# Expert stage of a hybrid block in 32-row blocks, computed expert order, four column groups per accumulation

## The diff under test

Blocks have 32 rows. The tokens of a block are gathered as 128 rows of 256 elements (four quarters of a token beside each other), so that two 128x128 transposes turn them and one copy evacuates them; the modulation has moved to VectorE in the mixer stage. Gate and up are one accumulation over four column groups of 32 (gate columns 0 to 255, 256 to 511, up columns 0 to 255, 256 to 511), and the down product is one over four groups of 256 output columns. The halves are gone: each block has one silu, one product, one pair of hidden transposes, one copy. Weight rows are laid out in pieces of 4 KB for w1 and w3. The planner ranks the experts by their number of blocks and puts them in a fixed pattern of ranks (AHEAD) after experts 0 to 2; the weight loads read the expert's number from that order. Each block's output goes to its own 32 rows of y_d, in one transfer, and the part of y_d that may stay unwritten is cleared earlier.

```diff
-BLK = 64
+BLK = 32
+Q4 = P // BLK
+QW = D // Q4
 NE = 32
+SETS = 3
 MAX_BLOCKS = 2 * T // BLK + NE
 MAX_EXPERT = T // BLK
+AHEAD = [18, 20, 1, 14, 24, 4, 11, 27, 5, 21, 3, 19, 13, 7, 26, 2, 15, 10, 28, 8, 17, 0, 16, 12, 23, 9, 6, 22, 25]
...
             def load_gate_up(b, e):
-                sp.dma_start(W1[b], w1[0][e].rearrange("o (p k) f -> (o p) (k f)", p=P)).then_inc(w1_in[b], 16)
-                sp.dma_start(W3[b], w3[0][e].rearrange("o (p k) f -> (o p) (k f)", p=P)).then_inc(w3_in[b], 16)
+                for W, src, arrived_in in ((W1[b], w1, w1_in[b]), (W3[b], w3, w3_in[b])):
+                    sp.dma_start(W.rearrange("p (q r) -> p q r", q=Q4),
+                                 src[0][e].rearrange("o (q p c) f -> (o p) q (c f)", q=Q4, p=P)).then_inc(arrived_in, 16)
...
-            sp.wait_ge(rows_ready, 1)
-            for b in range(2):
-                sp.wait_ge(n2_out[b], 16 * NT // 2)
-
-
-            load_gate_up(2, slice(2, 3))
-            sp.wait_ge(w1_in[2], 16)
+            for dst, src, arrived_in, freed in (
+                    (late[0], w1, w1_in[2], ((n2_ready, NT),)),
+                    (late[1], w3, w3_in[2], ((t2_done, NT), (rt_done, NT - 1), (n2_out[0], 16 * NT // 2), (n2_out[1], 16 * NT // 2)))):
+                for signal, value in freed:
+                    sp.wait_ge(signal, value)
+                sp.dma_start(dst.rearrange("p (q r) -> p q r", q=Q4),
+                             src[0][2:3].rearrange("o (q p c) f -> (o p) q (c f)", q=Q4, p=P)).then_inc(arrived_in, 16)
+            sp.wait_ge(rt_done, NT)
             load_down(2, slice(2, 3))
-
-            def load_expert(b, e, turn):
-                last = sp.value_load(bendi[0:1, bass.ds(e - SETS, 1)], min_val=1, max_val=MAX_BLOCKS)
+            sp.wait_ge(plan_ready, 1)
+            sp.wait_ge(order_ready, 1)
+
+            def load_expert(b, p, turn):
+                e = sp.value_load(orderi[0:1, bass.ds(p, 1)], min_val=0, max_val=NE - 1)
+                last = sp.value_load(bendi[0:1, bass.ds(p - SETS, 1)], min_val=1, max_val=MAX_BLOCKS)
                 sp.wait_ge(w3_in[b - 1], turn * 16 + (16 if b else 0))
-                sp.wait_ge(gu_done[1], last)
+                sp.wait_ge(gu_done, last)
                 load_gate_up(b, bass.ds(e, 1))
...
             def gather():
                 nc.gpsimd.indirect_dma_start(
-                    out=xg[0:BLK, :], out_offset=None, in_=n2_d,
-                    in_offset=bass.IndirectOffsetOnAxis(ap=pick[0:BLK, 0:1], axis=0)).then_inc(xg_in, 16)
+                    out=xg, out_offset=None, in_=n2_d,
+                    in_offset=bass.IndirectOffsetOnAxis(ap=pick[:, 0:1], axis=0)).then_inc(xg_in, 16)
...
             def evac_block(count):
 
                 act.wait_ge(xg_t, count)
-                for k in range(KD):
-                    last = nc.scalar.activation(xT[:, k * BLK:(k + 1) * BLK], bank(0)[:, k * BLK:(k + 1) * BLK],
-                                                ACT.Identity, bias=modc[:, 3, k:k + 1], scale=modc[:, 4, k:k + 1])
-                last.then_inc(xT_evac, 1)
+                nc.scalar.activation(xT, bank(0)[:, 0:QW], ACT.Copy).then_inc(xT_evac, 1)
 
             nc.scalar.preload_act_table(ACT.Silu)
+            act.wait_ge(table_ready, 1)
+            act.wait_ge(order_ready, 1)
+            for dst, src in ((g2, ln2_g), (b2, ln2_b)):
+                act.dma_start(dst, src.broadcast_to([P, D])).then_inc(tail_rows, 16)
             evac_block(1)
-            act.wait_ge(rows_ready, 1)
+            act.wait_ge(plan_ready, 1)
             total = act.value_load(bendi[0:1, NE - 1:NE], min_val=1, max_val=MAX_BLOCKS)
             with act.Fori(0, total) as j:
-                row = act.value_load(row0i[0:1, bass.ds(j, 1)], min_val=0, max_val=2 * T)
-                for half in range(2):
-                    f = slice(half * 2 * P, (half + 1) * 2 * P)
-                    act.wait_ge(gu_done[half], j + 1)
-                    nc.scalar.activation(sl[BLK:P, f], bank(2 + half)[0:BLK, 0:2 * P], ACT.Silu).then_inc(silu_out, 1)
+                act.wait_ge(gu_done, j + 1)
+                nc.scalar.activation(sl[2 * BLK:P, :], bank(2)[0:2 * BLK, 0:QW], ACT.Silu).then_inc(silu_out, 1)
                 evac_block(j + 2)
                 act.wait_ge(y_scaled, j + 2)
-                for half in range(2):
-                    act.dma_start(y_d[bass.ds(row, BLK), half * HALF:(half + 1) * HALF],
-                                  yo[half * BLK:(half + 1) * BLK, :]).then_inc(y_out, 16)
+                act.dma_start(y_d[bass.ds(j * BLK, BLK), :].rearrange("r (q c) -> q r c", q=Q4),
+                              yo).then_inc(y_out, 16)
...
+            def modulated_norm(t):
+
+                src, r = x2[:, t, :], rbuf[t % 2]
+                V.bn_stats(stats[:, 1, 0:6], src[:, 0:512])
+                link(V.bn_stats(stats[:, 1, 6:12], src[:, 512:1024]))
+                V.bn_aggr(mv[:, 1, :], stats[:, 1, :]).then_inc(var_ready, 1)
+                n_norm[0] += 1
+                dve.wait_ge(var_ready, n_norm[0])
+                link(V.scalar_tensor_tensor(r, src, mv[:, 1, 0:1], sc2, ALU.subtract, ALU.mult))
+                dve.wait_ge(rstd_ready, n_norm[0])
+                V.scalar_tensor_tensor(r, r, rstd[:, 1, :], sh2, ALU.mult, ALU.add).then_inc(n2_ready, 1)
...
+            link(V.scalar_tensor_tensor(key, nblk, 64.0, tie, ALU.mult, ALU.add))
+            link(V.transpose(key_col, key))
+            link(V.tensor_tensor(above, key, key_col, ALU.is_gt))
+            link(V.tensor_reduce(spread[:, 0:1], above, AX.X, ALU.add))
+            link(V.tensor_scalar(at_place, place_rank, spread[:, 0:1], None, ALU.is_equal))
+            link(V.transpose(place_of, at_place))
+            link(V.tensor_tensor(own_col, place_of, nblk, ALU.mult))
+            link(V.tensor_reduce(spread[:, 1:2], own_col, AX.X, ALU.add))
+            row_of(spread[:, 1:2], own_row)
+            link(V.tensor_tensor_scan(bend, ones[:, 0:NE], own_row, 0.0, ALU.mult, ALU.add))
+            link(V.tensor_tensor(bstart, bend, own_row, ALU.subtract))
+            link(V.tensor_tensor(above, at_place, bstart, ALU.mult))
+            link(V.tensor_reduce(spread[:, 2:3], above, AX.X, ALU.add))
+            row_of(spread[:, 2:3], first)
...
             with dve.Fori(0, total) as j:
-                for half in range(2):
-                    f = slice(half * 2 * P, (half + 1) * 2 * P)
-                    dve.wait_ge(silu_out, j * 2 + 1 + half)
-                    V.tensor_tensor(hid[BLK:P, f], sl[BLK:P, f], bank(2 + half)[BLK:P, 0:2 * P], ALU.mult).then_inc(hid_ready[half], 1)
-                    dve.wait_ge(ht_done, j * 2 + 1 + half)
-                    V.tensor_copy(hidT[:, half * P:(half + 1) * P], bank(4 + half)[:, 0:P]).then_inc(ht_evac[half], 1)
+                dve.wait_ge(silu_out, j + 1)
+                V.tensor_tensor(hid[2 * BLK:P, :], sl[2 * BLK:P, :], bank(2)[2 * BLK:P, 0:QW], ALU.mult).then_inc(hid_ready, 1)
+                dve.wait_ge(ht_done, j + 1)
+                V.tensor_copy(hidT[:], bank(4)[:, 0:4 * BLK]).then_inc(ht_evac, 1)
                 dve.wait_ge(y_done, j + 1)
-                dve.wait_ge(y_out, j * 32 + 16)
-                V.tensor_tensor(yo, bank(6), gt2, ALU.mult).then_inc(y_scaled, 1)
-
-
-            dve.wait_ge(y_out, total * 32 + 16)
+                dve.wait_ge(y_out, j * 16 + 16)
+                V.tensor_tensor(yo, bank(6)[:, 0:QW], gt2, ALU.mult).then_inc(y_scaled, 1)
...
             def transpose_tokens():
-                v = xg[0:BLK, :].rearrange("p (d k) -> p k d", k=KD)
-                for k in range(KD):
-                    last = nc.tensor.transpose(bank(0)[:, k * BLK:(k + 1) * BLK], v[:, k, :], ident[0:BLK, 0:BLK])
+                v = xg.rearrange("p (m c) -> p c m", c=2)
+                for c in range(2):
+                    last = nc.tensor.transpose(bank(0)[:, c * P:(c + 1) * P], v[:, c, :], ident)
...
+            def transpose_hidden():
+                pe.wait_ge(hid_ready, gated)
+                pe.reg_add(gated, gated, 1)
+                for c in range(2):
+                    last = nc.tensor.transpose(bank(4)[:, c * 2 * BLK:(c + 1) * 2 * BLK], hid[2 * BLK:P, c * P:(c + 1) * P],
+                                               ident[2 * BLK:P, 2 * BLK:P])
...
-                    for half in range(2):
-                        if half:
-
-                            pe.wait_ge(xg_in, arrivals)
-                            pe.reg_add(arrivals, arrivals, 16)
-                            transpose_tokens()
-                        f = slice(half * 2 * P, (half + 1) * 2 * P)
-                        for k in range(KD):
-                            if half and k == KD // 2:
-                                transpose_hidden(0)
-                            x_k = xT[:, k * BLK:(k + 1) * BLK]
-                            M(bank(2 + half)[0:BLK, 0:2 * P], lhsT=x_k, rhs=w1v[:, k, f], start=(k == 0), stop=(k == KD - 1))
```

(147 more changed lines are left out.)

84 lines of the change are left out of this document (32 added, 52 removed).

## The computation

```python
# x: tokens after the mixer; h = layer_norm(x) * (1 + sc2) + sh2
g_logits = xt @ w_group + b_group            # 4 groups, the best one is taken
e_logits = (xt @ w_sub + b_sub)              # 8 experts of that group, top 2
weights = p_sel * softmax(top_v)
...
def expert_block(args):                      # w1, w3: 1024 x 512, w2: 512 x 1024
    xblk, e = args
    hid = jax.nn.silu(xblk @ w1[e]) * (xblk @ w3[e])
    return hid @ w2[e]
...
x = layer_norm(ALPHA * x + gt2 * ffn) * ln2_g + ln2_b
```

## Where the time went without the edit

| what | value |
|---|---|
| time, median of 3 runs (lowest, highest) | 1502.84 us (1500.63, 1508.67) |
| the profiled execution's span | 1505.2 us |
| PE busy | 1351.2 us (90%) |
| DVE, ACT, POOL busy | 610.4, 383.6, 91.2 us |
| expert stage: first tokens landed to last output written | 772 to 1446 us |
| silu activations (two per block) | 96, mean 375 ns |
| products of silu and up (two per block) | 96, mean 424 ns |
| weight transfers of 2 MB in the stage | 96, median 12.4 us to landing |
| HBM read | 276.7 MB |

### Its profile

The page is one execution under the profiler, slowest core; times in us unless marked ns, Lnnn a source line. Parts: engine busy times, 40 slices in busy tenths (PEclk is TensorE's granted clock), DMA queues, the critical chain, the costliest instruction groups (busy, mean ns, idle before and its releaser), DMA issues.

```text
span 1505.2 us, 19389 instructions
## 1 busy us (share of the span) xinstructions
PE 1351.2 (90%) x7122; PEld 749.4 (50%) x7123; DVE 610.4 (41%) x1335; ACT 383.6 (25%) x926; POOL 91.2 (6%) x137
## 2 busy tenths in 40 slices
PE   5899999999999987999669999999888877999964
PEld 3444555445555655455435555555444444555532
DVE  4564666526566565467761111111111111111128
ACT  1200122324433342123212222222111211222213
POOL 0000000000000000000000000000000000000034
PEclk9999999999999995999769999999989998999987
DMA  9954300200000041221647866949999999989354
GB/s 322 326 181 177 112 0 1 88 24 1 0 1 1 1 122 61 88 81 60 251 167 269 325 250 218 367 174 385 394 396 395 392 383 389 391 305 376 130 195 168
DMA packets 70285, 299.86 MB, mean 199 GB/s; under 512 B 9042, under 2 KB 10354, under 8 KB 61924
## 3 DMA queue, kind: packets, MB, share of 16 engines
q1 hardware_dynamic: 48208, 250.62, 43.9%
q10 hardware_dynamic: 15348, 25.35, 5.1%
q0 software_dynamic: 6688, 23.34, 4.7%
HBM read 276.73 MB, written 22.55 MB: 199 GB/s over the span
## 4 chain that ended last, share of the span: by engine, by line
PE 79%; DVE 9%; issue 5%; ACT 4%; DMA 2%; ACTq 1%; POOL 0%; POOLq 0%; DVEq 0%
PE ps L1510 24%; PE ps L1237 13%; PE ps L1522 9%; PE ps L1444 8%; PE ps L1369 4%; PE ps L1477 3%; PE ps L1313 3%; PE ps L1486 2%; PE ps L1264 2%; PE ps L1203 2%; DVE area L1108 1%; ACT area L664 1%; PE ps L1511 1%; PE ps L1290 1%; PE ps L1372 1%
## 5 line engine op out<-in xcount | busy, mean ns | idle before, releaser
L1510 PE MATMUL ps<-ring,area 128*64 128x256 f32 x1088 | 269.1, 398 | 30.4 <-issue 27.8
L1511 PE MATMUL ps<-ring,area 128*64 128x256 f32 x1088 | 269.3, 398 | 0.0
L1237 PE MATMUL ps<-hx,ring 128*128 128x512 f32 x544 | 260.3, 618 | 5.0 <-DVE hx L804 4.2
L1510 PEld LDWEIGHTS ps<-ring,area 128*64 128x64 f32 x1088 | 148.9, 143 | 123.7 <-issue 59.5
L664 ACT ACTIVATE area<-ps 64x256 f32<-64x256 f32 x96 | 36.0, 375 | 511.6 <-PE ps L1511 511.6
L1108 DVE TENSOR_TENSOR area<-area,ps 64x256 f32<-64x256 f32 x96 | 40.7, 424 | 309.4 <-ACT area L664 309.4
L1237 PEld LDWEIGHTS ps<-hx,ring 128*128 128x128 f32 x544 | 100.6, 196 | 107.8 <-issue 106.9
L1511 PEld LDWEIGHTS ps<-ring,area 128*64 128x64 f32 x1088 | 148.9, 143 | 0.0
L1522 PE MATMUL ps<-ring,area 128*64 128x512 f32 x544 | 130.0, 598 | 0.0
L1510 PE MATMUL ps<-area 128*64 128x256 f32 x448 | 114.0, 406 | 12.8 <-issue 12.8
L651 ACT ACTIVATE area<-ps,modc 128x64 f32<-128x64 f32 x392 | 121.0, 414 | 16.0 <-PE ps L1477 14.7
(11 more groups left out here) (256 smaller groups left out, 1574.4 us busy)
## 6 DMA issues: line engine op xcount, KB each, us to landing
ring<-in_w SPq DMA_DIRECT2D x66, 2048.0 KB, 12.4
area<-in_w SPq DMA_DIRECT2D x30, 2048.0 KB, 12.5
ring<-in_ada_w SPq DMA_DIRECT2D x12, 2048.0 KB, 9.9
y_d<-area ACTq DMA_DIRECT2D x96, 128.0 KB, 5.9
ring<-in_w_in SPq DMA_DIRECT2D x5, 2048.0 KB, 8.7
area<-in_x ACTq DMA_DIRECT2D x8, 512.0 KB, 4.2
n_d<-area ACTq DMA_DIRECT2D x8, 512.0 KB, 2.9
out<-ring SPq DMA_DIRECT2D x8, 512.0 KB, 2.6
```

The source lines that it names most:

```text
L1237: last = M(bank(z % 2), lhsT=stationary[:, k], rhs=hT[:, k, half * HALF:(half + 1) * HALF], start=(k == 0), stop=(k == KD - 1))
L1510: M(bank(2 + half)[0:BLK, 0:2 * P], lhsT=x_k, rhs=w1v[:, k, f], start=(k == 0), stop=(k == KD - 1))
L1511: last = M(bank(2 + half)[BLK:P, 0:2 * P], lhsT=x_k, rhs=w3v[:, k, f], start=(k == 0), stop=(k == KD - 1))
```

## Measured

Change in run time: +5.6%.

The kernel became slower: 1585.8 us median of 4 runs (1584.17 to 1588.26) against 1503.32 us, a ratio of 1.0557 with a 95% interval of 1.053 to 1.0585. The forecast was 1469 us and its range ended at 1535 us.

A forecast was written before the change was run, and what follows sets the result against it. The gather was to bound the expert stage: 79 x 8.1 = 640 us in place of 674, planning and mixing changing by 2 us at most, so 1503 - 34 gives 1469 us, between 1400 and 1535 us.

The forecast's parts named there:

- The blocks and PE's pace: Expert stage: 79 blocks, PE alone about 7.4 us each, with gate and up 3.4 us and down 1.7 us.
- What limits next is the gather: Expert stage: gather, requested only once the previous token tile is transposed, sets an 8.1 us cycle; 79 blocks take 640 us.
- The gather itself: Expert stage, token gather: half the bytes and smaller weight pieces bring landing to about 6.5 us, the cycle to 8.1 us.
- The new order wins back the stalls: Expert stage: the new expert order spreads the weight loads, so most of 72 us of stalls goes.
- The 467 us for all weights: Expert stage: time to load the weights of 29 experts, 6.29 MB each, at 392 GB/s.
- The way to the other side: Expert stage: gather still lands in 7.6 us or more, cycle 9.1, stage 719, kernel 1548 us; slower overall given 0.24.
- The rivals: Follow-ups' other explanations for the slow store or blocks, such as small weight pieces or waits that would occur anyway; no chances given.

## Review

### Why the prediction was wrong

The main cause, outright: the output store of each block is one transfer whose outermost dimension is 4, so 4 of the 16 DMA engines carry it: where little else moves, four of its 1 KB pieces and four of the 4 KB weight pieces start in every 0.197 us (a piece is a run of bytes that one engine moves at once). Beside weight loads it lands in about 11.6 us, a block needs 7.2 us, and with one output tile the output of the next block must wait for it. With the store alone written as one run of 128 rows, the same bytes in another order than the combine reads them, its pieces passed in 1.7 us beside loads in place of 6.8, the kernel took 1423.8 us in place of 1585.8 us, and the wait for the store fell from 333 us to 2.4 us. With the store alone written as four transfers of 32 rows each, every byte in its right place, it took 1421.8 us. These two are the kernels with the store spread over all 16 engines. The change is therefore two effects: about -81 us (1423.8 against 1505.2 us for the kernel before, run beside it) from the blocks, the column groups, the order and all else, and +162 us from the store's form.

- *The blocks and PE's pace: right.* The forecast was 79 blocks at 7.4 us on PE; there are 78, and 7.19 us from one down product to the next where nothing else holds. Four column groups keep the pace of two: 64 gate and up matmuls of 128x256 take 3.49 us (forecast 3.4), and the down product 1.93 to 1.97 us (forecast 1.7). That is 0.22 us for each four matmuls, one in every group, where the two groups of 64 of before started two in 0.21 us. 78 x 7.19 = 561 us, where the forecast had 585.
- *"What limits next is the gather": this step failed.* The cycle of the output tile (scaling, store, landing, next scaling) was never set beside the new block time, and the sum has no term for it: it stands at nothing without a reason. Before, a store landed in 5.9 us at the median inside a block of 12.5 us. The diff makes the block shorter and turns the store from two transfers of 64 rows into one with 4 outermost. Measured, 40 of the 77 steps from one output scaling to the next took 11.9 us at the mean, 4.7 us over PE's pace. Together that is 40 x 4.7 = 188 us over the pace, and with 78 x 7.19 = 561 us it makes 749 of the stage's 751 us.
- *The gather itself: right in mechanism, too high in size.* The forecast was 6.5 us to landing and a cycle of 8.1 us. (The terms of the cycle as they stand add up to 8.0.) It landed in 5.8 us at the median, at most 7.5. With the store spread it does set the pace: PE waited for it 59 times, its landing ends 53% of the chain between 780 and 1350 us, and the stage was 587 us = 78 x 7.5 against the 640 us forecast. These 53 us cover the 45 us by which the kernel with the store in one run of 128 rows is faster than the forecast of 1469 us.
- *The new order wins back the stalls: right, and larger than said.* The forecast counted most of 72 us. With the store in four transfers of 32 rows, the experts in their plain order 0 to 31 cost 1500.9 us in place of 1421.8 us, 79 us, and weight loads end 39% of the stage's chain. So the small blocks without the computed order end where the kernel before did (1503.9 us). The 467 us for all weights in the forecast come to 465 us (29 x 6.29 MB at 392 GB/s), which decides nothing.
- *The way to the other side: the wrong one was named.* A gather that keeps landing late was to give 1548 us. The gather landed sooner than forecast; the slow path was the store.
- *What was not thought of:* the clock. Over the stage the granted clock was 0.87, against 0.96 before and 0.99 with the store spread (773 to 1360 us). From 1000.8 to 1004.4 us it was 0.50, which is the lower level of 1.2 GHz; PE had waited 3.3 us before the hidden transposes ahead of it, and the down product there took 3.64 us in place of 1.93. It went down together with the waits, and what it cost was not measured by itself.

The rivals fell on runs: with w1 and w3 loaded in 16 KB pieces as before, the kernel took 1643.1 us, so the small weight pieces are not what slows the store. With two output tiles and the same store it took 1465.2 us: the wait is the larger part of the damage, but 41 us remain, and there the weights end 43% of the stage's chain. In that run weight pieces started at no more than the rate of about 4 engines for 53.5 us of the stage, against 4.5 us with the store spread. So the store seems to hold the loads up on its 4 engines; no run isolates it. And the old kernel, given only a store with 2 outermost, went from 1503.9 to 1714.1 us with stores of 31 us.

The Trainium skill, page "DMA: Bandwidth & Descriptors", section "Why a DMA increments its semaphore by 16 and not by 1", says that a transfer runs on the largest number of engines up to 16 that divides the slowest dimension of both its access patterns, and that of a transfer issued from SyncE or ScalarE only those engines post a completion. The traces agree: a store left 4 completion packets (of 4 bytes, behind its data) for a slowest dimension of 4, 2 for 2, and 16 for 32, 64 or 128.

The DMA records take the 11.6 us to landing apart: 4.0 us at the median from the issue to the first piece, 6.8 us of pieces, 0.2 us to the last completion packet, and the rest until VectorE starts. What stays open is why the first piece comes after 4.0 us beside loads and after 1.2 us without; with the store in one run of 128 rows it was 3.6 and 0.85 us, so the number of engines is not the reason.

### What to carry to other kernels

When a diff rewrites a DMA's access pattern, read its outermost dimension on both sides before its bytes. In these runs stores with 32, 64 or 128 outermost ran on all 16 engines, one with 4 on 4 and one with 2 on 2, and a store on few engines waited there behind everything else. Joining several small transfers into one saves little at the issue (four took 0.32 us each and one 0.34 or 0.55 us; in the old kernel two took 0.49 us each and one 1.02 us) and can cost far more in landing, so count the completion packets per transfer in the page's queue rows. When blocks get shorter, list every single-buffered loop (tile, transfer, tile free again) and set each of its cycles against the new block time, above all the ones that nothing waited for before.

### What the runs showed of the hardware that was not expected

- A transfer on few engines seems to hurt its neighbours too. With two output tiles and the store on 4 engines, weight pieces started at the rate of about 4 engines or less (4 to 16 in half a microsecond, where a full stream starts 50) for 53.5 us of the stage, against 4.5 us with the store spread and the same weights.
- Two queues on one engine alternated by piece, not by bytes: 1 KB of store for each 4 KB of weights, a pair on each of 4 engines in every 0.197 us. So the size of the other queue's pieces sets the landing (11.6 us beside 4 KB pieces, about 15 us where 16 KB pieces were among them).
- The first piece of a store came 4.0 us after its issue beside weight loads and 1.2 us after it without them on 4 engines, and on 16 engines 3.6 and 0.85 us.
